# Constant matmuls in TensorE's pauses of the last stage of an attention and delta-rule block

## The chip, the cores and the metric

One Trainium2 chip, 8 cores, one program on all of them. Each core computes 128 of the 1024 tokens of the output. The metric is the device time in microseconds of the slowest core. In the profile, PE is TensorE's matmuls and PEld its weight loads, DVE is VectorE, ACT is ScalarE, POOL is GpSimd, SP the engine that issues most DMAs.

## The reference

One block of a model with 1024 tokens, width 1024 and 256 context tokens. Two branches read the same normalised input, their outputs are gated, added and projected, and a gated feed-forward layer follows.

```
q, k, v     = mla_query(...), mla_key_value(...)          # 8 heads, softmax attention
o_mla       = attend(q, [k, k_ctx], [v, v_ctx])
of, ob      = chunk_gated_delta(forward), chunk_gated_delta(backward)   # 4 delta heads, recurrence over chunks
o_dn        = gated_rmsnorm(of + ob, z, g_dn_out)
y_a         = o_mla @ w_o_mla
y_b         = o_dn  @ w_o_dn
y           = (sigmoid(gate_a) * y_a + sigmoid(gate_b) * y_b) @ w_out
x           = x + gt1 * rmsnorm(y, g_post_mix)
u           = modulate(rmsnorm(x, g_pre_ffn), sh2, sc2)
x           = x + gt2 * rmsnorm((silu(u @ w_g) * (u @ w_u)) @ w_ffn_out, g_post_ffn)    # hidden width 2816
```

## The kernel before

Every engine walks the same list, `PLAN`, that the function `plan()` writes once: a step has a key such as `("yb", 0)` and, where TensorE writes PSUM for it, the banks from which its bank is taken in turn. An engine does its own share of each step in the order of the list and meets the others only at semaphores: `filled` waits for TensorE's result, `drained` for its reader, and `take` makes TensorE wait until the bank that it is about to write has been read. So the order on each engine is the order of the list, and a step that waits holds all that is behind it on its engine.

The end of the list, which the change touches, runs in this order on TensorE:

- The recurrence of the delta heads. `kt`, `ks`, `x`, `su` are its four products for a unit; `qs`, `oks`, `ox` and `o` (line L1785, helper `four`) make the output of the core's own tile from the two states `Sown` and `SF`. A helper `filler()` slips in, one at a time, products that wait for nothing there: `z` and `g` (L1801) and at last `("ya", 0)` and `("ya", 1)`, the output product of the attention heads (L2061, `ps<-slots,kqo`), each for 512 of 1024 columns.
- `dnorm`: ScalarE and VectorE normalise and gate the heads' output `osb`. `yT` (L1792) transposes it to `ynT`, `("yb", 0)` and `("yb", 1)` (L2061, `ps<-slots,ynT`) are the second output product. VectorE gates and adds both into `merged` (rows name it `gates`).
- `mT` (L1792) transposes `merged`, `("y", 0)` and `("y", 1)` multiply with `w_out` (L1817).
- `res1` on VectorE and ScalarE: the first residual, the norm and the modulation, into `tmp`. `u2T` (L1792) transposes that. The feed-forward layer follows: `fg` and `fu` (L1817) for i = 0 to 10, each 24 matmuls of one 1 MB piece of weights, VectorE's product `hb` (L1745), its transpose `hT` (L1792), and then `fo` (L2093).

The weights from `("o", 0)` on are multiplied in two parts, a high one and a rest, so that one product takes three matmuls. The parts are made once for each piece: ScalarE copies the piece to `whi` (L1254), VectorE subtracts to get `wlo` (L1725); one `split()` in the plan stands for both. A piece lies in one of four slots of `slots`, which SP fills by DMA from `wring` (L772). The next load into a slot is issued when the piece there has been split, and a part's buffer is free when TensorE has read what was in it four pieces earlier. The order in VectorE's queue for the last `fu`: the `wlo` of piece `("fo", 2)` stands ahead of `hb`.

TensorE's float32 matmuls take two passes, and each pass has a record of its own in the profile: four matmuls of 128x512 are eight records.

Of the kernel before, what the change touches and what calls it, by code (L numbers as in the profile page):

```python
# [28 lines left out]
DH, DK = 4, 128  # L29
GRID_W, ROPE_BASE = 64, 10000.0  # L30
FF = 2816
NFF = FF // P
# [87 lines left out]
def plan():  # L120
# [171 lines left out]
    def split():  # L292
        if splits:
            n = splits.pop(0)
            add(("high", n))
            add(("split", n))
# [15 lines left out]
    for entry in scan([8]):  # L312
        add(*entry)
        filler()
    while fillers:
        filler()
    add(("zg",))
    for kind in ("qs", "oks", "ox"):
# [1 line left out]
            add((kind, u), B if kind != "qs" else A)  # L320
    add(("o",), B)
    add(("dnorm",))
    split()
    add(("yT",), A)
    split()
# [28 lines left out]
    add(("res2",))  # L354
    return out


PLAN = plan()

# [90 lines left out]
def hybrid_block(nc, xg, xo, wring, wck, wukv, cols, tri_in, lev_in, rope_in, flag_in, b_mod, g_post_mix, g_pre_ffn,  # L450
# [9 lines left out]
    with stack:  # L460
# [294 lines left out]
        def state_ready(eng, u):  # L755

            if u in (1, 11):
                drained(eng, ("su", u - 1))
            else:
                eng.wait_ge(s_SF, min(u - 1, 8) if u < NF else 8)  # L760
# [1001 lines left out]
        def _(pe):  # L1762
# [12 lines left out]
            def four(key, pairs, transpose=False):  # L1775
# [9 lines left out]
                            mm = pe.matmul(at, l, r, start=(n == 0), stop=(n == len(ops) - 1))  # L1785
                full(key, mm)

            def transposes(key, sources, rows=P, cols=P):

                b = take(key)  # L1790
                for q, a in enumerate(sources):
                    mm = pe.transpose(ps[0:rows, b, q * cols:(q + 1) * cols], a, ident)  # L1792
                full(key, mm)
# [32 lines left out]
            for key, _ in PLAN:  # L1826
# [148 lines left out]
                elif kind == "dec":  # L1975
                    u = key[1]
                    pe.wait_ge(s_lg, u + 1)
                    b = take(key)
                    full(key, pe.matmul(ps[:, b, :], tGT if u < NF else tLT, lg[:, u % 2].rearrange("p h n -> p (h n)"), start=True, stop=True))
                elif kind == "kk":  # L1980
                    u = key[1]
                    four(key, lambda h: [(kseg(u, h), kseg(u, h))])
                elif kind == "kq":
                    u = key[1]
                    four(key, lambda h: [(kseg(u, h), qT[:, h])])
                elif kind == "mod2":
                    j = key[1]
                    pe.wait_ge(s_rowsel, 1)
                    pe.wait_ge(s_part, j + 1)
                    b = take(key)  # L1990
                    for a in range(2):
                        i = 2 * j + a
                        mm = pe.matmul(ps[0:NROW, b, 0:CW], rowsel[:, NROW - 1 - i:2 * NROW - 1 - i], part[:, j % 2, a],
                                       start=(a == 0), stop=(a == 1))
                    full(key, mm)
                elif kind in ("z", "g"):
                    project(key, own_u, [key])
                elif kind in ("tr0", "tr1"):
                    u = key[1]
                    if kind == "tr0":  # L2000
                        if u == GROUPS[0][0]:
                            first_done(pe)
                        if u == GROUPS[1][0]:
                            prep_done(pe)
                    else:
                        drained(pe, ("h0", u))
                    four(key, lambda h: V[:, u, h], transpose=True)
                elif kind in ("w0", "w1"):
                    u = key[1]
                    n = ORDER.index(u)  # L2010
                    if kind == "w0":
                        pe.wait_ge(s_ul[n % 4], 16 * (n // 4 + 1))
                    drained(pe, ("tr" + kind[1], u))
                    four(key, lambda h: [(Ul[:, n % 4, h], VT[:, n % 4, h])])
                elif kind in ("h0", "h1"):
                    u = key[1]
                    n = ORDER.index(u)
                    drained(pe, ("w" + kind[1], u))
                    four(key, lambda h: [(Wt[:, n % 4, h], V[:, u, h])])
                elif kind == "kt":  # L2020
                    four(key, lambda h: kseg(key[1], h), transpose=True)
                elif kind in ("ks", "oks"):
                    u = key[1]
                    state_ready(pe, u)
                    S = {11: SB, OWN_F: Sown}.get(u, SF)
                    four(key, lambda h: [(kseg(u, h), S[:, h])])
                elif kind in ("x", "ox"):
                    u = key[1]
                    n = CHAIN.index(u)
                    drained(pe, ("h1", u))  # L2030
                    if u in (0, 10):
                        pe.wait_ge(s_vld[n % 2], 16 * (n // 2 + 1))
                        r = vld
                    else:
                        drained(pe, (kind.replace("x", "ks"), u))
                        r = rr
                    four(key, lambda h: [(V[:, u, h], r[:, n % 2, h])])
                elif kind == "su":
                    u = key[1]
                    n = CHAIN.index(u)  # L2040
                    drained(pe, ("kt", u))
                    drained(pe, ("x", u))
                    four(key, lambda h: [(kst[:, n % 2, h], vn[:, n % 2, h])])
                elif kind == "qs":
                    state_ready(pe, key[1])
                    S = Sown if key[1] == OWN_F else SF
                    four(key, lambda h: [(qT[:, h], S[:, h])])
                elif kind == "o":
                    for u in (OWN_F, OWN_B):
                        drained(pe, ("ox", u))  # L2050
                    pe.wait_ge(s_QK, 2)
                    nf, nb = CHAIN.index(OWN_F) % 2, CHAIN.index(OWN_B) % 2
                    four(key, lambda h: [(QK[:, 0, h], vn[:, nf, h]), (QK[:, 1, h], vn[:, nb, h])])
                elif kind in ("ya", "yb"):
                    c = key[1]
                    if kind == "yb":
                        drained(pe, ("yT",))
                    w = wide(landed(pe, ("o" + kind[1], c)), DH)
                    b = take(key)
                    for k in range(DH):  # L2060
                        mm = pe.matmul(ps[:, b, :], (oaT if kind == "ya" else ynT)[:, k], w[:, k], start=(k == 0), stop=(k == DH - 1))  # L2061
                    full(key, mm)
                elif kind == "yT":
                    pe.wait_ge(s_yn, 1)
                    transposes(key, [osb[:, 0, h] for h in range(DH)])
                elif kind == "mT":
                    pe.wait_ge(s_merged, key[1] + 1)
                    transposes(key, [merged[:, (4 * key[1] + q) * P:(4 * key[1] + q + 1) * P] for q in range(4)])
                elif kind == "y":
                    for c in range(2):  # L2070
                        drained(pe, ("mT", c))
                    project_parts(key, mT, [("o", 2 * key[1]), ("o", 2 * key[1] + 1)])
                elif kind == "u2T":
                    pe.wait_ge(s_u2, key[1] + 1)
                    transposes(key, [tmp[:, (4 * key[1] + q) * P:(4 * key[1] + q + 1) * P] for q in range(4)])
                elif kind in ("fg", "fu"):
                    for c in range(2):
                        drained(pe, ("u2T", c))
                    project_parts(key, u2T, [key])
                elif kind == "hT":  # L2080
                    i = key[1]
                    drained(pe, ("fu", i))
                    transposes(key, [hb[:, i % 2, q * P:(q + 1) * P] for q in range(2)])
                elif kind == "fo":
                    i = key[1]
                    drained(pe, ("hT", i))
                    banks = [take(("f", c)) for c in range(2)] if i == 0 else banks
                    w = parts(("fo", i), 2)
                    for a in range(2):
                        k = 2 * i + a  # L2090
                        for c in range(2):
                            for m, (x, y) in enumerate(CROSS):
                                mm = pe.matmul(ps[:, banks[c], :], hT[:, x, k], w[y][:, a, c * 512:(c + 1) * 512],  # L2093
                                               start=(k == 0 and m == 0), stop=(k == NFF - 1 and m == 2))
                            if k == NFF - 1:
                                full(("f", c), mm)
                    if i < NFF // 2 - 1:
                        mm.then_inc(s_fo, 1)
# [59 lines left out]
```

## Time and profile before

| | |
|---|---|
| median of 3 runs | 749.93 us (735.8, 749.93, 750.66) |
| the profiled execution | 733.06 us |
| its span on the slowest core (core 5) | 731.2 us |
| spans of the cores | 718.0 to 731.2 us |
| PE busy | 632.6 us (87%) |
| DVE, ACT busy | 446.8 us (61%), 313.9 us (43%) |
| mean granted TensorE clock, core 5 | 0.942 |

PEclk in the profile is the granted clock: 1.00 is 2.4 GHz and 0.50 is 1.2 GHz; a value between is a stretch that holds some of both. Times in rows count from the start of the core's own span.

### The profile page before, as it was taken

Reading aid. Unit: us, or ns where it says so; the run is one execution under the profiler, and the core shown is the slowest. Engines: PE = TensorE matmul, PEld = TensorE weight load, DVE = VectorE, ACT = ScalarE, POOL = GpSimd, SP = SyncE. Lnnn points to the kernel's source line nnn. Section 1 sums busy time; section 2 is a strip of 40 time slices with the busy share of each in tenths; the row PEclk is TensorE's granted clock in tenths of the full one; section 3 lists DMA queues with packets and bytes.
Section 4 is the critical chain, followed back from the end, with each engine's and each line's share of the span. In section 5 each row is a group of like instructions: output and inputs, shape, how many; then the busy total and the mean of one; then the engine's idle time right before and its main releaser. Section 6 shows DMA issues by size and latency. Waiting matters only on the chain.

```text
span 731.2 us, 9673 instructions; the slowest of 8 cores (718.0 to 731.2 us)
## 1 busy us (share of the span) xinstructions
PE 632.6 (87%) x3618; PEld 515.7 (71%) x3618; DVE 446.8 (61%) x749; ACT 313.9 (43%) x510; POOL 90.8 (12%) x105
## 2 busy tenths in 40 slices
PE   4488799999898999998868899998998684999796
PEld 1137789888786874565535699988985564999785
DVE  0468754886776633454898406775543647788864
ACT  0457622743144547345445433222111336677662
POOL 0000000000000001320796300132210002000000
PEclk9879999999999999999879899999999797899899
DMA  8986073064645341424200183311347375899970
GB/s 255 321 289 232 0 230 116 1 209 151 205 156 230 116 152 56 180 86 85 64 1 12 46 240 101 89 57 30 130 143 260 106 277 221 258 336 341 345 274 29
DMA packets 50497, 117.53 MB, mean 161 GB/s; under 512 B 16816, under 2 KB 35428, under 8 KB 39188
## 3 DMA queue, kind: packets, MB, share of 16 engines
q1 hardware_dynamic: 49876, 113.77, 46.5%
q0 software_dynamic: 288, 2.62, 1.1%
q8 instruction: 30, 0.49, 0.3%
q10 hardware_dynamic: 288, 0.52, 0.2%
q14 instruction: 15, 0.12, 0.1%
HBM read 108.99 MB, written 7.42 MB: 159 GB/s over the span
## 4 chain that ended last, share of the span: by engine, by line
PE 64%; DVE 11%; DMA 11%; ACT 8%; issue 5%; SPq 2%; DVEq 0%; ACTq 0%
PE ps L1885 16%; PE ps L1785 13%; PE ps L1801 6%; DMA slots<-wring 6%; PE ps L2093 4%; PE ps L1817 4%; DMA xu<-xg 4%; PE ps L1792 2%; PE ps L2061 2%; PE ps L1833 2%; PE ps L1781 2%; PE ps L1940 2%; PE ps L1959 2%; PE ps L1973 2%; PE ps L1947 2%
## 5 line engine op out<-in xcount | busy, mean ns | idle before, releaser
L1725 DVE TENSOR_TENSOR wlo<-slots,whi 128x2048 fp32r<-128x2048 f32 x36 | 82.4, 2291 | 25.5 <-ACT whi L1254 25.3
L1254 ACT ACTIVATE whi<-slots 128x2048 fp32r<-128x2048 f32 x37 | 70.7, 1917 | 28.1 <-DMA slots<-wring 15.9
L1817 PE MATMUL ps<-whi,mT 128*128 128x256 f32 x416 | 78.7, 291 | 3.1 <-DVE mT L1731 1.5
L1885 PE MATMUL ps<-x_hi,wvk 128*128 128x434 f32 x192 | 69.9, 364 | 0.0
L1817 PEld LDWEIGHTS ps<-whi,mT 128*128 128x128 f32 x416 | 66.9, 198 | 3.6 <-DVE mT L1731 1.9
L1885 PE MATMUL ps<-x_hi,slot_lo 128*128 128x434 f32 x192 | 68.9, 359 | 0.0
L1885 PE MATMUL ps<-x_lo,wvk 128*128 128x434 f32 x192 | 68.9, 359 | 0.0
L1817 PE MATMUL ps<-wlo,mT 128*128 128x256 f32 x208 | 60.0, 289 | 0.0
L918 POOL TENSOR_TENSOR lg<-tri,gU 128x512 f32<-128x512 f32 x13 | 13.7, 1053 | 311.8 <-DVE kqo L1445 287.8
L1552 DVE SCALAR_TENSOR_TENSOR QK<-slots,scb,QK 128x256 f32<-128x256 f32 x112 | 45.0, 477 | 0.0
L1801 PE MATMUL ps<-slots,uo 128*128 128x256 f32 x192 | 42.8, 380 | 0.1
L1817 PEld LDWEIGHTS ps<-wlo,mT 128*128 128x128 f32 x208 | 41.1, 198 | 0.0
L1833 PE MATMUL ps<-slots,scb 128*2 128x256 f32 x128 | 30.6, 402 | 10.2 <-DMA slots<-wring 10.2
L1801 PEld LDWEIGHTS ps<-slots,uo 128*128 128x128 f32 x192 | 35.9, 190 | 4.9 <-issue 0.4
L1885 PEld LDWEIGHTS ps<-x_hi,slot_lo 128*128 128x128 f32 x192 | 36.1, 188 | 1.9
L1885 PEld LDWEIGHTS ps<-x_hi,wvk 128*128 128x128 f32 x192 | 36.2, 188 | 1.7
L1885 PEld LDWEIGHTS ps<-x_lo,wvk 128*128 128x128 f32 x192 | 36.1, 188 | 1.7
L1603 DVE TENSOR_TENSOR Wt<-ps,levels 128x512 f32<-128x512 f32 x26 | 17.9, 690 | 29.6 <-PE ps L1785 29.6
L1833 PEld LDWEIGHTS ps<-slots,scb 128*2 128x2 f32 x128 | 11.1, 88 | 29.4 <-issue 13.9
L1218 ACT ACTIVATE VT<-ps 128x512 f32<-128x512 f32 x26 | 14.9, 608 | 39.0 <-PE ps L1781 38.8
L1863 PE MATMUL ps<-wck_hi,x_hi 128*128 128x304 f32 x80 | 26.1, 326 | 5.8 <-ACT t L1025 3.5
L2093 PE MATMUL ps<-whi,hT 128*128 128x512 f32 x88 | 29.0, 413 | 0.0
(270 smaller groups left out, 1333.1 us busy)
## 6 DMA issues: line engine op xcount, KB each, us to landing
slots<-wring SPq DMA_DIRECT2D x85, 1024.0 KB, 7.7
xu<-xg SPq DMA_DIRECT2D x8, 651.0 KB, 23.2
d_U<-Ub SPq DMA_DIRECT2D x13, 256.0 KB, 2.3
Ul<-d_U SPq DMA_DIRECT2D x13, 256.0 KB, 3.2
vld<-d_vt SPq DMA_DIRECT2D x13, 256.0 KB, 3.6
m<-d_mod POOLq DMA_DIRECT2D x1, 2048.0 KB, 9.2
wck_raw<-wck SPq DMA_DIRECT2D x1, 1216.0 KB, 27.2
d_vt<-levels SPq DMA_DIRECT2D x4, 256.0 KB, 8.2
```

Source lines behind the costliest of these rows:

```text
L1218: act.activation(VT[:, n % 4], heads(b), ACT.Copy).then_inc(s_read[b], 1)
L1254: act.activation(whi[n % NHI][:], w, ACT.Copy).then_inc(s_hi, 1)
L1552: own.mark(dve.scalar_tensor_tensor(out=part[:, j % 2, a], in0=w, scalar=scb[:, k, 0:1], in1=part[:, j % 2, a], op0=ALU.mult, op1=ALU.add))
L1603: dve.tensor_tensor(Wt[:, n % 4], heads(b), lev.unsqueeze(1).broadcast_to([P, DH, P]), ALU.mult).then_inc(s_read[b], 1)
L1725: dve.tensor_tensor(wlo[n % NLO][:], slot(SPLITS[n]), whi[n % NHI][:].bitcast(F32), ALU.subtract).then_inc(s_lo, 1)
L1785: mm = pe.matmul(at, l, r, start=(n == 0), stop=(n == len(ops) - 1))
L1801: mm = pe.matmul(ps[:, b, c * CW:(c + 1) * CW], stationary(k), w[:, k], start=(k == 0), stop=(k == KD - 1))
L1817: mm = pe.matmul(ps[:, b, c * CW:(c + 1) * CW], stationary[:, x, k], w[y][:, k], start=(k == 0 and m == 0), stop=(k == KD - 1 and m == 2))
L1833: mm = pe.matmul(ps[0:2, b, 0:CW], scb[:, k], w[:, k], start=(k == 0), stop=(k == KD - 1))
L1863: mm = pe.matmul(ps[:, b, 0:CKW], (x_hi, x_lo)[x][:, k, t * TW + 1:t * TW + 1 + P], (wck_hi, wck_lo)[y][:, k], start=(k == 0 and m == 0), ...
L1885: mm = pe.matmul(ps[:, b, 0:XCH], w[y][:, k], (x_hi, x_lo)[x][:, k, XCH * c:XCH * (c + 1)], start=(k == 0 and n == 0), stop=(k == KD - 1 a ...
L2093: mm = pe.matmul(ps[:, banks[c], :], hT[:, x, k], w[y][:, a, c * 512:(c + 1) * 512], start=(k == 0 and m == 0), stop=(k == NFF - 1 and m = ...
```

## The change

Two edits. In `plan()`, the loop that empties the list of fillers leaves one, and one more `filler()` stands after `dnorm`. In TensorE's program, a function `idle(key)` issues a number of matmuls that the table `IDLE` gives for seven steps, 18 in all. Each multiplies the identity matrix with four constant triangles of 128 columns (512 columns) and writes the PSUM bank that the step is about to write; the step's own first matmul then overwrites it. They stand behind `take(key)`, which moves ahead of the step's own waits, and ahead of these waits.

```diff
@@ plan() @@
     for entry in scan([8]):
         add(*entry)
         filler()
-    while fillers:
+    while len(fillers) > 1:
         filler()
     add(("zg",))
...
     add(("o",), B)
     add(("dnorm",))
+    filler()
     split()
     add(("yT",), A)
@@
+IDLE = {("qs", OWN_F): 2, ("yb", 0): 1, ("mT", 0): 1, ("y", 0): 1, ("u2T", 0): 9, ("fg", 0): 1, ("hT", NFF // 2 - 1): 3}
@@ TensorE @@
+            def idle(key):
+
+                b = FILL[key][0]
+                for _ in range(IDLE.get(key, 0)):
+                    pe.matmul(ps[:, b, :], ident, tri[:, 2:].rearrange("p n q -> p (n q)"), start=True, stop=True)
...
                 elif kind == "qs":
+                    take(key)
+                    idle(key)
                     state_ready(pe, key[1])
...
                 elif kind in ("ya", "yb"):
                     c = key[1]
+                    w = wide(landed(pe, ("o" + kind[1], c)), DH)
+                    b = take(key)
+                    idle(key)
                     if kind == "yb":
                         drained(pe, ("yT",))
-                    w = wide(landed(pe, ("o" + kind[1], c)), DH)
-                    b = take(key)
...
                 elif kind == "u2T":
+                    take(key)
+                    idle(key)
                     pe.wait_ge(s_u2, key[1] + 1)
```

`mT`, `y`, `fg`, `fu` and `hT` get the same two lines as `u2T`.

TensorE's order around the end of the recurrence, before. `SF,kqo` ahead of `rr,V` is the recurrence's `("ks", 8)`, `Sown,kqo` the first `qs`, `tri,osb` is `yT`, `slots,kqo` are the two `ya`, `slots,ynT` the two `yb`.

```order
L1781 MATMUL ps<-tri,kqo 128x128 x4
L2061 MATMUL ps<-slots,kqo 128x512 x4
L1785 MATMUL ps<-SF,kqo 128x128 x4
L2061 MATMUL ps<-slots,kqo 128x512 x4
L1785 MATMUL ps<-rr,V 128x128 x4
L1785 MATMUL ps<-vn,kst 128x128 x4
L1785 MATMUL ps<-Sown,kqo 128x128 x4
...
L1785 MATMUL ps<-vn,QK 128x128 x8
L1792 MATMUL ps<-tri,osb 128x128 x4
L2061 MATMUL ps<-slots,ynT 128x512 x8
L1792 MATMUL ps<-tri,gates 128x128 x8
L1817 MATMUL ps<-whi,mT 128x256 x2
```

The same place on TensorE in the changed kernel; `ps<-tri 128x512` are the constant matmuls.

```order
L1784 MATMUL ps<-tri,kqo 128x128 x4
L2073 MATMUL ps<-slots,kqo 128x512 x4
L1788 MATMUL ps<-SF,kqo 128x128 x4
L2073 MATMUL ps<-slots,kqo 128x512 x4
L1788 MATMUL ps<-rr,V 128x128 x4
L1788 MATMUL ps<-vn,kst 128x128 x4
L1795 MATMUL ps<-tri 128x512 x2
L1788 MATMUL ps<-Sown,kqo 128x128 x4
...
L1788 MATMUL ps<-vn,QK 128x128 x8
L1801 MATMUL ps<-tri,osb 128x128 x4
L1795 MATMUL ps<-tri 128x512
L2073 MATMUL ps<-slots,ynT 128x512 x8
L1795 MATMUL ps<-tri 128x512
L1801 MATMUL ps<-tri,gates 128x128 x8
L1795 MATMUL ps<-tri 128x512
L1826 MATMUL ps<-whi,mT 128x256 x2
```

Both `slots,kqo` groups stand where they stood, inside the recurrence: the loop over `scan([8])` calls `filler()` after each of its steps and has taken both before the edited line is reached. What is new in the order is the constant matmuls.

TensorE between the last `fu` and the first `fo` in the changed kernel. `tri,hb` are the transposes `hT` 9 and `hT` 10; before, they stand in one row of four.

```order
L1826 MATMUL ps<-wlo,mT 128x256
L1801 MATMUL ps<-tri,hb 128x128 x2
L1795 MATMUL ps<-tri 128x512 x3
L1801 MATMUL ps<-tri,hb 128x128 x2
L2115 MATMUL ps<-whi,hT 128x512 x2
```

Three constant matmuls now stand between the two, and `hT` 10 comes behind them.

## Rows read from the trace of the kernel before

**Rows 1.** Spans and mean granted clock of three cores

```profile
core 0: 727.8 us, clock 0.950
...
core 5: 731.2 us, clock 0.942
core 6: 730.9 us, clock 0.940
```

**Rows 2.** Core 5 by stretch: from:to, length; busy time; PEclk; DMA share; GB/s

```profile
564.80:570.70 5.90, 5.88 (x27) 5.88 (x28) 3.17 (x11) 0.00 (x0) 0.00 (x0) 0.50 0.07 26
580.60:587.80 7.20, 6.51 (x11) 2.93 (x12) 4.59 (x2) 2.96 (x3) 0.00 (x0) 0.53 0.96 335
587.80:595.80 8.00, 5.33 (x18) 2.47 (x17) 4.06 (x6) 1.19 (x2) 0.00 (x0) 1.00 1.00 375
607.60:611.70 4.10, 0.00 (x0) 0.00 (x0) 3.25 (x2) 1.04 (x4) 3.66 (x1) 1.00 1.00 396
619.40:625.30 5.90, 5.90 (x28) 5.90 (x29) 4.49 (x2) 3.10 (x4) 0.00 (x0) 0.50 0.22 50
687.70:690.20 2.50, 0.02 (x1) 0.00 (x0) 1.50 (x2) 1.22 (x1) 0.00 (x0) 1.00 1.01 321
691.60:697.00 5.40, 5.37 (x14) 4.30 (x15) 2.96 (x3) 1.14 (x3) 0.00 (x0) 0.50 0.98 376
```

**Rows 3.** Timeline of core 5, PE: start, us, what, [idle before <- releaser]

```profile
564.82 2.08 PE L1785 MATMUL ps<-Sown,kqo 128*128 128x128 f32 x8 [2.42 <-DVE SF L1647]
...
580.59 0.79 PE L1792 MATMUL ps<-tri,osb 128*128 128x128 f32 x4 [3.83 <-DVE osb L1674]
...
582.06 9.97 PE L2061 MATMUL ps<-slots,ynT 128*128 128x512 f32 x16 [0.69 <-ACT ynT L1237]
...
593.62 0.66 PE L1792 MATMUL ps<-tri,gates 128*128 128x128 f32 x4 [1.14 <-DVE gates L1687]
...
595.80 0.48 PE L1817 MATMUL ps<-whi,mT 128*128 128x256 f32 x2 [1.53 <-issue]
...
615.87 1.97 PE L1792 MATMUL ps<-tri,tmp 128*128 128x128 f32 x8 [8.28 <-DVE tmp L1711]
619.37 0.77 PE L1817 MATMUL ps<-whi,mT 128*128 128x256 f32 x2 [1.53 <-DVE mT L1731]
...
691.63 0.69 PE L1792 MATMUL ps<-tri,hb 128*128 128x128 f32 x2 [3.92 <-DVE hb L1745]
```

**Rows 4.** Core 5, the price of a 512-column pass at either clock

```profile
551.62 3.60 PE L2061 MATMUL ps<-slots,kqo 128*128 128x512 f32 x8
...
583.93 0.34 PEld L2061 LDWEIGHTS ps<-slots,ynT 128*128 128x128 f32 x1 [0.52 <-issue]
584.78 0.34 PEld L2061 LDWEIGHTS ps<-slots,ynT 128*128 128x128 f32 x1 [0.52 <-issue]
```

**Rows 5.** Core 5, the heads' output arrives at VectorE

```profile
576.80 0.69 DVE L1669 TENSOR_TENSOR osb<-osb,ps 128x512 f32<-128x512 f32 x1 [2.16 <-PE ps L1785]
```

**Rows 6.** The same stretch on core 0 and its clock

```profile
565.37 1.16 PE L1785 MATMUL ps<-Sown,kqo 128*128 128x128 f32 x8 [2.43 <-DVE SF L1647]
...
575.15 0.69 DVE L1669 TENSOR_TENSOR osb<-osb,ps 128x512 f32<-128x512 f32 x1 [2.16 <-PE ps L1785]
...
565.30:575.10 9.80, 8.01 (x64) 7.45 (x64) 6.31 (x20) 0.00 (x0) 0.00 (x0) 1.00 0.04 16
```

**Rows 7.** The same stretch on core 6

```profile
564.57 2.08 PE L1785 MATMUL ps<-Sown,kqo 128*128 128x128 f32 x8 [2.42 <-DVE SF L1647]
...
575.37 0.69 DVE L1669 TENSOR_TENSOR osb<-osb,ps 128x512 f32<-128x512 f32 x1 [2.16 <-PE ps L1785]
```

**Rows 8.** Core 5 by stretch in the feed-forward layer, columns as in Rows 2

```profile
630.90:645.00 14.10, 14.10 (x120) 14.10 (x119) 11.94 (x9) 10.93 (x10) 0.00 (x0) 1.00 0.95 309
645.00:687.70 42.70, 42.70 (x358) 42.48 (x356) 36.27 (x28) 29.79 (x29) 0.00 (x0) 1.00 1.00 339
```

**Rows 9.** Core 5, what ends the pause ahead of the last `hT`

```profile
687.01 1.91 ACT L1254 ACTIVATE whi<-slots 128x2048 fp32r<-128x2048 f32 x1 [1.17 <-DMA slots<-wring]
...
688.95 2.29 DVE L1725 TENSOR_TENSOR wlo<-slots,whi 128x2048 fp32r<-128x2048 f32 x1 [1.00 <-ACT whi L1254]
691.16 0.42 DVE L1745 TENSOR_TENSOR hb<-ps,sg 128x256 f32<-128x256 f32 x1
```

**Rows 10.** Core 5, VectorE around the first `u2T`

```profile
618.58 0.69 DVE L1731 TENSOR_TENSOR mT<-ps,mT 128x512 fp32r<-128x512 f32 x1 [0.16 <-ACT mT L1279]
620.30 4.49 DVE L1725 TENSOR_TENSOR wlo<-slots,whi 128x2048 fp32r<-128x2048 f32 x2 [1.04 <-ACT whi L1254]
```

## Prediction before the run

> **What bounds the kernel now.** I read the spans first: core 5 ends last and core 6 stands 0.3 us behind it, core 0 three microseconds [rows 1]. A gain counts only as far as the slowest core has it, so every term below is asked of core 5 and of core 6. Then the granted clock by stretch on core 5, from the end of the recurrence on. Besides a last stretch when TensorE has ended, it shows four stretches at 0.50, which is 1.2 GHz: around 564.8 to 570.7, 580.6 to 587.8, the end of the pause before u2T up to 625.3, and 690.2 to 697.0 [rows 2]. Each of them begins in or just behind one of TensorE's pauses, and the timeline gives the pauses: 2.42 us before the first qs, 3.83 before yT, 0.69 before yb, 1.14 and 1.53 around mT, 8.28 before u2T, 1.53 before fg, 3.92 before the last hT [rows 3]. The pause at u2T began at full clock, 4.1 us of it passed so, and only then the clock fell [rows 2]. So the reader is to see two things in each place: how much matmul work follows at half rate, and whether TensorE's own work sets the end there. The second is not always so. From 645 to 687.7 TensorE is busy throughout, yet the loads run at 339 GB/s with all DMA engines full [rows 8], and the pause that follows is ended by a chain that starts at a load: the load lands, ScalarE splits, VectorE splits, and only then VectorE makes hb [rows 9]. In that layer two resources are within some per cent of each other.
>
> **The first edit.** It moves nothing. The order of both kernels shows both ya products inside the recurrence, where they were. Its price is 0, and so is its gain: the 3.83 us before yT stay bare, and I expect the clock to fall there as before. Moving take ahead of the other waits costs 0 as well: each of these banks was read long before, and the wait was there already.
>
> **The price of a constant matmul.** Eight passes of 512 columns took 3.60 us at full clock, two to a matmul; from one start to the next that is about 0.43, so 0.86 us for each matmul; at half clock the loads of weights stand 0.85 us apart, so 1.70 [rows 4]. No row shows a product of constants; I take these rows as its price, since its shape is the same, and the rivals treat what it does to the clock.
>
> **Before qs, 2 matmuls.** 1.72 us in a pause of 2.42: no delay. Core 0 had the same pause and kept 1.00; from its first qs to the arrival of the heads' output took it 575.15 - 565.37 = 9.78 us [rows 6]. Core 5 needed 576.80 - 564.82 = 11.98 [rows 3, 5], core 6 10.80 [rows 7]. With 0.7 us left of the pause I expect core 0's value everywhere: -2.2 on core 5, -1.0 on core 6, 0 on core 0. All that follows waits for this output, the loads of POOL too, so the gain passes on.
>
> **Before yb, 1 matmul.** The clock is low there (0.53), so it takes 1.70 us in a pause of 0.69 [rows 2, 3]: yb starts 1.0 us late. The work done at half rate up to the same rise is smaller by 0.5 us' worth, so the end of yb moves by +0.5. Bounds: +1.0 if the rise is put off too; -1.2 if a busier TensorE brings the rise forward by some 3 us. I take +0.5, as nothing in the rows shows the rise moving.
>
> **Around mT and y, 2 matmuls.** The one before mT delays its first transposes by 0.86, and 1.14 us of waiting stand behind them; the one before y lies in 1.53 us [rows 3]. Full clock on core 5 there already (1.00 from 587.8 to 595.8 [rows 2]). 0 us, bounds 0 and +0.3.
>
> **Before u2T and fg, 10 matmuls.** Nine take 7.74 us of 8.28, if the clock holds, and it is high when they start. Then the eight transposes (1.97 us at half clock) run like those of mT, four in 0.66 [rows 3], and VectorE's last step before fg, at 618.58 [rows 10], comes about 0.7 us earlier, the splits at 620.30 some 0.55. The one before fg, 0.86 us, fits into 1.53. Then fg runs at full rate: 5.9 us at half clock were 2.9 us' worth of work [rows 2]. If TensorE set the end of the layer, that would be -3.6 in all. It does not: the last hb waits for the stream of loads. What moves the stream is the earlier splits (0.55) and its slack early on: 14.1 us at 309 GB/s where 339 was to be had is 14.1 x (1 - 309/339) = 1.25 us of room [rows 8]. So -1.8, bounds -0.6 and -3.6. The rest goes into a longer pause before the last hT.
>
> The Trainium skill, "DMA: Bandwidth & Descriptors" (its table of limits at the top), gives about 358 GB/s as the limit of a core's HBM reads. By it the stream would need 42.7 x 339/358 = 40.4 us for the last stretch, 2.3 us less, TensorE would set the end and most of the 3.6 would be kept; the row's 339 with engines full is what I go by.
>
> **Before the last hT, 3 matmuls.** The pause becomes 3.92 + 3.6 - 1.8 = 5.7 us, of which three matmuls cover 2.6; about 3 us stay bare. A bare 2.42 was followed by a fall on cores 5 and 6 and not on core 0 [rows 3, 6, 7]; 3.92 by one on core 5. Held, the clock would save half of the 5.4 us of fo at 0.50 [rows 2], -2.7; nothing speaks for a sure hold or a sure fall. I take -1.3, bounds 0 and -2.7.
>
> **The sum.** Core 5: -2.2 + 0.5 - 1.8 - 1.3 = -4.8, so 726.4. Core 6: -1.0 + 0.5 - 1.8 - 1.5 (its pause is 1 us shorter, the cover better) = -3.8, so 727.1. Core 0, with the shorter low stretches, gains less but stands at 727.8 and ends near 726. The slowest is then at 727.1: -4.1 us from a span of 731.2. The profiled execution took 733.06, 1.9 more than its span, and becomes 729.0. It is 16.9 us below the median of the runs, 749.93, and 2.7 below the lowest, 735.8. Set against the median the forecast is 745.8 us.
>
> **The rivals.**
>
> Everything is kept: the stream follows TensorE (-3.6) and the clock holds into fo (-2.7). Core 5 gets -8.0, core 6 about -6.8, and then core 0 or 3 sets the end near 724: -7, 743. For it: VectorE and ScalarE are far from full in the layer; against it, the loads' 1.00. Chance 0.14.
>
> Nothing is kept behind yb: the stream sets the end at its old distance from u2T, and the clock falls in the last pause. Core 6 then gets -1.0 + 0.5 - 0.6 = -1.1: 748.8. For it: rows 8 and 9. Chance 0.19.
>
> Slower: constant matmuls keep TensorE busy and do not hold its clock. Then at u2T the clock falls after 4.1 us, when 4.8 of nine are done; the other 4.2 take 1.70 each, 7.1 us, and u2T starts at 607.6 + 4.1 + 7.1 = 618.8 instead of 615.87, 2.9 late. Everything behind it, the splits and their loads too, waits for that. With 1.0 at yb and 0.2 at fg that is +4.1: 754. It decides from a fall in the first 7 us of the nine. Against it: in no row did the clock fall while TensorE was busy. Chance 0.08.
>
> **How the numbers follow.** The forecast has 0.59, with an own range of 743.5 to 748. A run can tell about 2% (15 us) from no change, and no case comes near: within 2% has 0.94; 0.04 for faster and 0.02 for slower stand for what no row shows. The cases span 743 to 754. The three runs do not lie together, though: 735.8 against 749.93 and 750.66, and the median of the next three may stand at either. At the lower level the forecast is 735.8 - 4 = 732, and 728.8 with everything kept. The range must take in both levels: 728.5 to 752.
>
> **What would show it.** In the changed kernel's profile: PEclk 1.00 from the first qs to the heads' output and 9.8 us between them on each core; nine constant matmuls of 0.86 us ending just before u2T, and 1.00 from there to the last fg; a pause before the last hT longer than the 3.92 us, with matmuls in its first 2.6; the low stretch at yT and yb still there, with one constant matmul of 1.7 us in it; both ya inside the recurrence. I am wrong if the layer ends 3 us or more earlier relative to fg's start (then it was TensorE's), or if constants run at half clock.

## The result and the profile after

The changed kernel took 731.1 us (median of four executions: 730.75, 730.93, 731.27, 744.57) against 742.87 us for the kernel before in the same series (735.71, 735.8, 749.93, 750.66). Some executions of either kernel are disturbed on one die and about 2% longer; ratios here leave them out, medians hold them, and so my 745.8 us, set against a median of that kind, stands 15 us above the 731.1. The ratio is 0.9935, interval 0.9906 to 0.9964, which is 4.8 us of 735.8 (2.6 to 6.9 by the interval); I had forecast 4.1. The profiled execution took 730.75 us, 2.3 less than the 733.06 before it, against 729.0 forecast.

The page of the changed kernel, slowest core, and the spans by core (compare [rows 1]):

```profile
span 728.9 us, 9745 instructions; the slowest of 8 cores (711.9 to 728.9 us)
PE 639.2 (88%) x3654; PEld 515.3 (71%) x3654; DVE 445.2 (61%) x749; ACT 313.5 (43%) x510; POOL 91.3 (13%) x105
...
PEclk9779999999999999999888899999999999999999
```

```profile
core 0: 718.7 us, clock 0.963
core 1: 728.9 us, clock 0.956
...
core 5: 727.6 us, clock 0.956
```

Core 1 is now the last. A core's span also depends on when its recurrence ends, which differs by up to 13 us from core to core. So I compare stages, each measured from one event of the timeline to the next and averaged over the eight cores; the stages add up to the time from the first `qs` to the end of the kernel.

| us, mean of 8 cores | before | after | difference |
|---|---|---|---|
| first `qs` to the heads' output at VectorE | 11.02 | 9.81 | -1.21 |
| start of `yT` to start of `yb` | 1.68 | 2.62 | +0.94 |
| `yb` | 9.26 | 8.01 | -1.25 |
| `y` (of it waiting inside) | 12.62 (0.38) | 12.89 (0.84) | +0.27 |
| end of `y` to `u2T` | 8.24 | 8.25 | +0.01 |
| `u2T` to `fg` | 3.50 | 2.85 | -0.65 |
| `fg` to the last `hT` | 71.34 | 70.56 | -0.78 |
| last `hT` to the last `fo` | 32.47 | 30.40 | -2.07 |
| first `qs` to the end | 164.28 | 159.55 | -4.73 |

The sum agrees with the measured 4.8 us. The rest of the way, three stages, did not move.

Core 1 of the changed kernel by stretch, columns as in [rows 2]:

```profile
565.40:575.20 9.80, 8.01 (x64) 7.45 (x64) 6.32 (x20) 0.00 (x0) 0.00 (x0) 1.00 0.05 18
579.00:582.10 3.10, 3.06 (x7) 1.88 (x8) 2.29 (x1) 2.52 (x3) 0.00 (x0) 0.50 0.87 328
582.10:589.00 6.90, 6.90 (x17) 3.04 (x16) 3.74 (x4) 0.49 (x1) 0.00 (x0) 1.00 0.98 322
...
602.60:606.00 3.40, 3.40 (x19) 3.40 (x18) 3.40 (x3) 3.05 (x2) 0.26 (x1) 0.50 0.94 284
...
608.70:616.30 7.60, 7.60 (x19) 3.30 (x18) 6.04 (x7) 4.11 (x9) 2.31 (x1) 1.00 0.81 289
619.10:625.00 5.90, 5.90 (x49) 5.90 (x50) 5.04 (x3) 4.77 (x4) 0.00 (x0) 1.00 0.15 26
...
645.00:684.00 39.00, 39.00 (x329) 39.00 (x328) 32.81 (x26) 27.36 (x25) 0.00 (x0) 1.00 1.00 339
687.90:691.00 3.10, 3.10 (x5) 1.17 (x4) 2.63 (x2) 1.62 (x2) 0.00 (x0) 0.50 0.98 346
691.00:694.40 3.40, 3.40 (x15) 2.40 (x14) 2.93 (x3) 1.10 (x3) 0.00 (x0) 0.96 0.98 352
```

The two stretches at `qs` and at `fg` that stood at 0.50 in [rows 2] are at 1.00. The one at `yT` is still at 0.50 but ends after 3.1 us on this core and on two others; on the other five it lasts until 5.1 to 6.1 us behind the start of `yT`. Two are new to me: 602.6 to 606.0, and 687.9 to 691.0, where TensorE is doing nothing but constant matmuls at half clock.

Another one has gone that the rows of core 5 did not show. On cores 0 and 2 of the kernel before, `y` took 13.2 us and waited for nothing inside; the clock fell just behind its start. Core 0, first TensorE's row, then by stretch:

```profile
593.24 0.48 PE L1817 MATMUL ps<-whi,mT 128*128 128x256 f32 x2 [1.53 <-issue]
...
594.20:597.60 3.40, 3.40 (x18) 3.40 (x18) 0.32 (x1) 1.91 (x1) 0.00 (x0) 0.50 0.68 272
597.60:605.00 7.40, 7.40 (x64) 7.40 (x64) 6.61 (x4) 6.18 (x5) 0.00 (x0) 1.00 0.44 151
```

With the constants around `mT` and `y`, five cores have 11.75 us, and the other three wait for a load.

Core 1 of the changed kernel in its timeline, TensorE's rows and one of VectorE:

```profile
562.88 1.88 PE L1795 MATMUL ps<-tri 128*128 128x512 f32 x4
565.46 1.16 PE L1788 MATMUL ps<-Sown,kqo 128*128 128x128 f32 x8 [0.71 <-DVE SF L1650]
...
579.95 1.91 PE L1795 MATMUL ps<-tri 128*128 128x512 f32 x2
581.66 7.25 PE L2073 MATMUL ps<-slots,ynT 128*128 128x512 f32 x16
...
608.62 7.89 PE L1795 MATMUL ps<-tri 128*128 128x512 f32 x18
...
614.82 1.41 DVE L1714 SCALAR_TENSOR_TENSOR tmp<-tmp,stat,m 128x512 f32<-128x512 f32 x2 [0.52 <-ACT stat L973]
...
616.35 1.04 PE L1801 MATMUL ps<-tri,tmp 128*128 128x128 f32 x8
```

The prices of a constant were right: nine take 7.7 us from 608.62 to 616.35, 0.86 each, and the one before `yb` at half clock takes 1.7 (579.95 to 581.66).

On core 1, the slowest, the nine were too many. `u2T` follows them without a pause, 1.53 us behind the start of VectorE's last step (614.82). On core 5 it follows the same step by 0.81 us:

```profile
613.79 1.42 DVE L1714 SCALAR_TENSOR_TENSOR tmp<-tmp,stat,m 128x512 f32<-128x512 f32 x2 [0.52 <-ACT stat L973]
614.60 1.34 PE L1801 MATMUL ps<-tri,tmp 128*128 128x128 f32 x8 [0.38 <-DVE tmp L1714]
```

So they delayed core 1 by 0.7 us there.

### The profile page after: what moved, and what is told of

Its sections match the earlier page's. It is cut to its first block, busy times and chain, and to the rows that moved or that the text cites. A ratio compares the mean times of both kernels' runs of the same rounds, so it can differ in the third digit from the quotient of the medians.

```text
span 728.9 us, 9745 instructions; the slowest of 8 cores (711.9 to 728.9 us)
## 1 busy us (share of the span) xinstructions
PE 639.2 (88%) x3654; PEld 515.3 (71%) x3654; DVE 445.2 (61%) x749; ACT 313.5 (43%) x510; POOL 91.3 (13%) x105
## 3 DMA queue, kind: packets, MB, share of 16 engines
q0 software_dynamic: 288, 2.62, 1.1%
## 4 chain that ended last, share of the span: by engine, by line
PE 61%; DMA 13%; DVE 12%; ACT 8%; issue 4%; SPq 2%; DVEq 0%; ACTq 0%
PE ps L1894 16%; PE ps L1788 12%; DMA slots<-wring 8%; PE ps L1810 6%; PE ps L2115 4%; DMA xu<-xg 4%; PE ps L1801 2%; PE ps L1842 2%; DVE wlo L1728 2%; PE ps L1784 2%; PE ps L1795 2%; PE ps L1949 2%; ACT whi L1257 2%; PE ps L1968 2%; PE ps L1982 2%
## 5 line engine op out<-in xcount | busy, mean ns | idle before, releaser
L1894 PE MATMUL ps<-x_hi,slot_lo 128*128 128x434 f32 x192 | 68.9, 359 | 0.0
L1894 PE MATMUL ps<-x_lo,wvk 128*128 128x434 f32 x192 | 68.9, 359 | 0.0
L1172 ACT ACTIVATE prow<-ps,negm 128x512 f32<-128x512 f32 (+1 forms) x24 | 14.5, 613 | 31.1 <-DVE negm L1508 31.1
```

Source lines behind the costliest of these rows:

```text
L1894: mm = pe.matmul(ps[:, b, 0:XCH], w[y][:, k], (x_hi, x_lo)[x][:, k, XCH * c:XCH * (c + 1)], start=(k == 0 and n == 0), stop=(k == KD - 1 a ...
```

## The experiments

Ten kernels were run, in three series, each with its own runs of the kernel before. Line numbers in rows are those of the kernel concerned. "The pause ahead of the last `hT`" is counted here from the end of the last `fu`.

**Parts alone: u2T with fg, and qs.** Of the table only the named entries are kept.

```diff
-IDLE = {("qs", OWN_F): 2, ("yb", 0): 1, ("mT", 0): 1, ("y", 0): 1, ("u2T", 0): 9, ("fg", 0): 1, ("hT", NFF // 2 - 1): 3}
+IDLE = {("u2T", 0): 9, ("fg", 0): 1}     # e1
+IDLE = {("qs", OWN_F): 2}                # e2
```

> The changed kernel with only the constants before u2T (9) and fg (1); the 8 others are left out. If the stream of loads sets the end of the feed-forward layer: from the first fg to the last hT some 70 to 73 us on each core as in the kernel before, though TensorE's own work in it takes 65.5 instead of 67.5; gain over the kernel before 0.7 to 1.5 us (0.1 to 0.2%), and fo is at half clock at its start again (32 to 33 us). If TensorE sets the end there: first fg to last hT 2 us shorter than before on each core and a gain of 2.7 us or more (0.4%). In both, fg follows u2T after 2.9 us instead of 3.5.

> The changed kernel with only the two constants before qs; the 16 others are left out. From the first qs to the heads' output 9.8 us on every core, if the constants hold the clock, against 9.8 to 12.0 before. If this gain passes on: 1.2 us on the mean core, 2 us on a core that was slowest because of it (0.2 to 0.3%). If the loads of o2 take it back: the wait of y for them grows by as much, and the time is that of the kernel before. The other three low stretches are as in the kernel before.

e1 measured 0.9965 (0.9951 to 0.998). From `u2T` to `fg` 2.86 us, from `fg` to the last `hT` 69.65 where before had 71.34: the layer kept 1.7 of the 2.0 us by which TensorE's own work fell. The pause ahead of the last `hT` was 4.15 and `fo` took 32.47 as before. From the first `qs` to the end it was 162.16, 2.1 less. That lies between my two cases: 68.8 to 70.5 us for the layer is below the 70 to 73 of the first on five cores, and the gain does not reach the 2.7 us of the second. e2 measured 0.9964 (0.9946 to 0.9982). All cores had 9.78 to 9.79 us from `qs` to the output (9.78 to 12.01 before), and 1.25 less to the end. Both parts work, and each by the stage it stands in.

**hb first, and the loads in another order.** In e3 the split of the piece `("fo", 2)` is put behind the last `hb`, so that VectorE makes `hb` earlier. In e4 the slots that the first splits free are not refilled before `("yb", 1)`, and then with the pieces of `y` first.

```diff
 # e3, plan()
             add((kind, i), A)
-            split()
+            if (kind, i) != ("fg", NFF // 2 - 1):
+                split()
+        if i == NFF // 2 - 1:
+            split()
 # e4, SP
-                    freed.setdefault(last_use(names[before]), []).append(n)
+                    use = last_use(names[before])
+                    freed.setdefault(("yb", 1) if use in (("split", 0), ("split", 1)) else use, []).append(n)
+            freed["yb", 1].sort(key=lambda n: names[n][0] != "o")
```

> The changed kernel with one split moved: the parts of piece fo 2 are made behind the last hb instead of ahead of it, on ScalarE and VectorE. If the pause before the last hT is the queue on VectorE (hb behind a split that waits for a load), it shrinks from 3.4 to 7.4 us to 1 to 3 (three constants take 2.6 of it now and become its length), and the time falls by 2 to 4 us (0.3 to 0.5%) against the changed kernel. If the loads set the end anyway, the same wait turns up a few pieces later in fo, which grows from 30.4 to 33 or more, and the time stays.

> The changed kernel with two loads of SP in another order: those of fg 0 and fu 0 are issued behind the ones of o 2 and o 3 instead of ahead. If y waits for o 2 because its load stands behind these two, the wait inside y (0 to 2.6 us, 0.84 on the mean core) goes to 0 on all cores and the clock no longer falls in it; gain up to 2.6 us on a core that had it, 0 to 1 on the median of runs. If it stands behind the 2.5 MB of m2 and xin instead, the wait stays. The first fg could wait for its own load then; there are 10 us of room.

e3 measured 0.9913 (0.9887 to 0.994), and 158.18 us from the first `qs` to the end, 1.4 less than the changed kernel where I expected 2 to 4. The pause shrank from 5.05 to 4.08 us, and it did not end with `hb`. Core 5, its slowest, in the timeline:

```profile
683.96 0.42 DVE L1743 TENSOR_TENSOR hT<-ps,hT 128x256 fp32r<-128x256 f32 x1
684.29 0.41 DVE L1751 TENSOR_TENSOR hb<-ps,sg 128x256 f32<-128x256 f32 x1
684.43 2.84 PE L1798 MATMUL ps<-tri 128*128 128x512 f32 x6 [1.90 <-DVE hT L1743]
...
687.11 0.38 PE L1804 MATMUL ps<-tri,hb 128*128 128x128 f32 x2
```

`hb` is ready at 684.70. The constants waited for VectorE's read of the bank, began at 684.43, and `hT` had to wait for them until 687.11: 2.4 us that the filling itself costs, on each of the eight cores.

e4 measured 0.991 (0.988 to 0.994). The waiting inside `y` is 0.00 on every core, where the changed kernel had 2.64, 2.06 and 2.06 us on cores 1, 0 and 7, and `y` takes 11.75 everywhere. What it removed is to be seen on core 1 of the changed kernel:

```profile
596.92 1.92 ACT L1257 ACTIVATE whi<-slots 128x2048 fp32r<-128x2048 f32 x1 [5.13 <-DMA slots<-wring]
598.87 2.29 DVE L1728 TENSOR_TENSOR wlo<-slots,whi 128x2048 fp32r<-128x2048 f32 x1 [6.29 <-ACT whi L1257]
601.31 0.47 PE L1826 MATMUL ps<-whi,mT 128*128 128x256 f32 x2 [2.64 <-DVE wlo L1728]
```

The load lands late, ScalarE splits, VectorE splits, TensorE waits 2.64 us; 1.3 us later the clock falls to 0.50 for 3.4 us. Core 6 of the kernel before had 2.14 us of this wait, without a fall behind it; I had no term for it.

**The first edit, made to work.** The move of `("ya", 1)` behind `dnorm` happens here, since the loop over `scan([8])` no longer takes the last filler.

```diff
     for entry in scan([8]):
         add(*entry)
-        filler()
+        if len(fillers) > 1:
+            filler()
```

> The changed kernel with the first edit made to work: the loop over the last unit of the recurrence leaves one filler, so the second ya product does stand behind dnorm, in TensorE's pause before yT. If the pause is what puts the clock down, it stays up through yT and yb: yb takes 6.9 us and not 7.2 to 8.8, the constant in front of it 0.9 and not 1.7. The recurrence loses 3.6 us of TensorE work, of which 1 to 2 us were on its path. Against it: o 1 can be loaded only behind the second ya, 20 us later than now, and o 2 behind it on SP; I expect y to wait 2 to 6 us for them (0.8 now). Sum: 0 +- 2 us against the changed kernel.

Its five executions took 733.66 to 763.85 us, median 750.96. Only the first of these figures can be set against the kernel before, 733.12 to 734.14, so no interval can be given. The slowest span was 731.8, and from the first `qs` to the end it took 164.92, 5.4 more than the changed kernel. The pause is filled and the clock holds: `yb` takes 7.12 us on every core. But on core 1 the second `ya` ends at 578.68, where in the changed kernel it ended at 560.19. Its slot comes free some 18 us later, and the loads behind it are late. Core 1:

```profile
575.08 3.60 PE L2074 MATMUL ps<-slots,kqo 128*128 128x512 f32 x8
...
579.07 0.66 PE L1802 MATMUL ps<-tri,osb 128*128 128x128 f32 x4 [0.40 <-DVE osb L1678]
580.42 7.12 PE L2074 MATMUL ps<-slots,ynT 128*128 128x512 f32 x16
588.88 1.91 ACT L1258 ACTIVATE whi<-slots 128x2048 fp32r<-128x2048 f32 x1 [8.52 <-DMA slots<-wring]
590.83 2.29 DVE L1729 TENSOR_TENSOR wlo<-slots,whi 128x2048 fp32r<-128x2048 f32 x1 [8.85 <-ACT whi L1258]
...
594.57 1.11 PE L1802 MATMUL ps<-tri,gates 128*128 128x128 f32 x4 [6.16 <-DVE gates L1691]
```

ScalarE waits 8.52 us for the piece, VectorE behind it, and the gating of `merged` stands behind VectorE's split, so `mT` waits 6.16 us. From the end of `yb` to `y` it is 10.24 us instead of 3.78. The clock then falls here instead (by stretch, PEclk is the third number from the right):

```profile
580.40:587.60 7.20, 7.20 (x18) 3.34 (x18) 1.57 (x1) 0.00 (x0) 0.00 (x0) 1.00 0.97 406
...
594.50:598.00 3.50, 3.10 (x10) 1.96 (x10) 2.16 (x5) 1.19 (x2) 0.00 (x0) 0.50 0.89 353
```

So the edit as described would have been a loss against the changed kernel. The place that the product left shows a fall too: PEclk on core 1 is 0.50 from 560.6 to 564.0, ahead of the first `qs`, and six of the eight cores have one there.

**Without the three constants at the last hT.**

```diff
-... ("fg", 0): 1, ("hT", NFF // 2 - 1): 3}
+... ("fg", 0): 1}
```

> The changed kernel without the three constants before the last hT. If they pay by holding the clock: fo takes 32 to 33 us on most cores instead of 30.4, and the time rises by 1.5 to 2 us. If they cost on the cores that end last, because they start late (behind the read of their bank) and delay the last hT: the pause there falls from 7.3 to about 5 us, fo rises by 2, and the time stays within 1 us of the changed kernel.

e6 measured 0.996 (0.9943 to 0.9976), not apart from the changed kernel's interval. `fg` to the last `hT` 69.39 instead of 70.56, `fo` 31.75 instead of 30.40, from the first `qs` to the end 159.58 and 159.55. The three constants gave back 1.35 us of clock. The 1.2 us that the layer is longer with them are only in part their delay. `hT` starts 1.23 us behind the end of `hb` on core 1 of the changed kernel, 0.93 on core 5, at most 0.2 on the others: 0.36 in the mean, and 0.10 in e6. The other 0.9 us lie ahead of `hb`, on VectorE and in the loads, where no constant stands; the kernels e9, e5 and e4 with the same three constants have 69.78, 69.98 and 70.20. So what the three are worth on balance is not settled by e6. How they delay `hT`, core 1 of the changed kernel:

```profile
684.88 2.29 DVE L1728 TENSOR_TENSOR wlo<-slots,whi 128x2048 fp32r<-128x2048 f32 x1 [1.17 <-ACT whi L1257]
...
687.09 0.42 DVE L1740 TENSOR_TENSOR hT<-ps,hT 128x256 fp32r<-128x256 f32 x1
687.56 4.54 PE L1795 MATMUL ps<-tri 128*128 128x512 f32 x6 [2.75 <-DVE hT L1740]
...
690.29 0.42 DVE L1748 TENSOR_TENSOR hb<-ps,sg 128x256 f32<-128x256 f32 x1
...
691.94 0.38 PE L1801 MATMUL ps<-tri,hb 128*128 128x128 f32 x2
```

The bank that the constants write is last read by VectorE's half of an earlier `hT`, and that read stands behind a split. So the pause was bare for 2.75 us, the clock fell, the constants ran at half of it until about 691.3 and were through at 692.1, and `hT` began 1.2 us after `hb` was ready (690.71).

**Putting it together.** e7 has the edits of e3 and e4 and, in place of the three constants, two ahead of the last `hT` in a bank that has long been read. e8 has in addition no split on GpSimd (VectorE makes that piece's `wlo`), and six constants instead of nine before `u2T`.

```diff
 # e7, TensorE, kind "hT"
-                    take(key)
-                    idle(key)
+                    if i == NFF // 2 - 1:
+                        drained(pe, ("y", 0))
+                        for _ in range(2):
+                            pe.matmul(ps[:, 6, :], ident, tri[:, 2:]..., start=True, stop=True)
 # e8, besides
-POOL_SPLITS = (SPLITS.index(("fu", 0)),)
+POOL_SPLITS = ()
-... ("u2T", 0): 9 ...
+... ("u2T", 0): 6 ...
```

> The changed kernel with three things: the loads of fg 0 and fu 0 behind those of o 2 and o 3; the split of piece fo 2 behind the last hb; and before the last hT two constants in place of three, in the bank of y 0, which was read long ago, so that they wait for nothing. If the constants' own wait and length set the pause in the run with hb ahead, the pause before the last hT is 2.3 to 2.7 us on every core (it was 2.9 to 5.0 there) and the clock holds into fo (30.4 us). From the first fg to the last hT 68 us on each core. Time 3 to 4 us below the run with hb ahead alone if both gains add: about 0.983 of the kernel before.

> The kernel of the run before this one, with the one split that GpSimd makes given to VectorE, and six constants before u2T in place of nine. The traces show VectorE's sum of one column (128x1) in this pause at 2.8 to 3.9 us, ending within 0.05 us of GpSimd's subtraction, where it takes 0.15 us elsewhere. If the subtraction holds VectorE up, the sum takes 0.15 us and the pause before u2T falls from 8.2 to about 6 us, since VectorE's own 2.3 us for the split come between; 1.5 to 2 us of gain. If not, the pause keeps its 8.2 us or grows by the 2.3.

e7 measured 0.9872 (0.9831 to 0.9913), 723.04 us against 733.81, where I had expected 0.983. Its core 6, the slowest:

```profile
680.96 1.88 PE L2110 MATMUL ps<-tri 128*128 128x512 f32 x4
...
683.69 0.42 DVE L1753 TENSOR_TENSOR hb<-ps,sg 128x256 f32<-128x256 f32 x1
...
684.16 0.44 PE L1806 MATMUL ps<-tri,hb 128*128 128x128 f32 x2 [1.31 <-DVE hb L1753]
```

The constants follow the last product at once, `hT` follows `hb` at once, and the pause is 3.32 us here. It is 1.77 on five cores, where `hb` was ready before the constants ended and `hT` waited 0.1 to 1.0 us for them; in the mean `hT` starts 0.37 us behind `hb`. The clock held on all (`fo` 30.36).

e8 measured 0.9832 (0.9815 to 0.9848), 721.53 us; its interval lies clear of the changed kernel's, not of e7's. Its gain over e7 is 2.6 us in the mean from the first `qs` to the end, and 2.4 of them lie between `y` and `u2T` (8.57 to 6.14). The cause shows in a VectorE instruction on one column (that e8 also has three constants fewer there does not matter for it, since `u2T` waited for VectorE in both). First the kernel before, core 5, then e8, core 1:

```profile
606.20 5.06 POOL L907 TENSOR_TENSOR wlo<-slots,whi 128x2048 fp32r<-128x2048 f32 x1 [27.12 <-ACT whi L1254]
...
608.45 2.83 DVE L1696 TENSOR_TENSOR stat<-stat 128x1 f32<-128x1 f32 x1 [1.56 <-ACT gates L1264]
611.31 0.29 ACT L1268 ACTIVATE stat<-stat,eps 128x1 f32<-128x1 f32 x1 [3.00 <-DVE stat L1696]
```

```profile
604.96 0.15 DVE L1704 TENSOR_TENSOR stat<-stat 128x1 f32<-128x1 f32 x1
605.14 0.29 ACT L1276 ACTIVATE stat<-stat,eps 128x1 f32<-128x1 f32 x1 [0.92 <-DVE stat L1704]
```

The sum over 128x1 takes 0.15 us alone, on all eight cores of e8. Beside GpSimd's subtraction, which ends at 611.26, it ends at 611.28.

**Without the constant before yb, and twelve before u2T.**

```diff
-IDLE = {("qs", OWN_F): 2, ("yb", 0): 1, ("mT", 0): 1, ("y", 0): 1, ("u2T", 0): 9, ...
+IDLE = {("qs", OWN_F): 2, ("mT", 0): 1, ("y", 0): 1, ("u2T", 0): 9, ...                  # e9
+IDLE = {("qs", OWN_F): 2, ("yb", 0): 1, ("mT", 0): 1, ("y", 0): 1, ("u2T", 0): 12, ...   # e10
```

> The change without the one constant ahead of yb. If that matmul costs nothing on balance (later start of yb by 0.9 us, earlier end of the low-clock stretch), the ratio to the kernel before is that of the changed kernel, 0.9935, within 0.001, and from the start of yT to the end of yb passes the same time, 10.6 us mean over the cores. If, as I had written, it costs 0.5 us, yT to the end of yb is 10.1 or less and the kernel is 0.5 us faster. If it brings the rise of the clock forward, yb's own 16 passes take 9.3 us again, as before, and 1.7 from yT to yb: 10.9 or more.

> Twelve constants before u2T in place of nine. Nine took 7.6 us of an 8.25 us pause; twelve would take about 10.2 us at full clock, so u2T starts 2.0 us later than its release, and everything behind it, the splits and their loads too: +2.0 us to the changed kernel, some 733 where that stands at 731. If the stream of loads is so far from the layer's end that it does not matter, only part of it shows, under 1 us.

e9 measured 727.18 us at the median. The ratio, 726.3, 726.58 and 727.79 us against 733.41 and 733.95 for the kernel before, is 0.991, from too few for an interval. From `yT` to the start of `yb` 1.89 us, `yb` 9.16: 11.05 in all, where the changed kernel has 10.63. So the constant does bring the rise forward and saves 0.4 us up to the end of `yb`. It does not keep it: `y` takes 12.08 without it and 12.89 with it, and the waits for loads inside it are 0.25 and 0.84. The other kernels with this constant and the old order of loads point the same way: 0.54 us of these waits in e3 and 0.88 in e6, against 0.38, 0.06 and 0.00 in the kernel before, e1 and e2. That fits loads that land at their own time and take back what an earlier `yb` gains; no run tests it. By the end of `y` the constant has cost 0.4 us here, and e9 is no slower than the changed kernel. Whether it is really faster, these executions do not settle.

e10 measured 745.33 at the median; the two that count for a ratio are 729.94 and 731.28, level with the changed kernel. `u2T` starts 10.14 us behind `y`; averaged over cores 0 to 5, which have a mean clock of 0.96 as in the changed kernel, this is 2.0 more, and the time to the end is 159.85 against 159.78. The layer gave back half of it: `fg` to the last `hT` took 69.86 there against 70.84, the last pause 4.4 against 5.3. The other half came ahead of `u2T` and has nothing to do with the twelve: 0.35 us up to the end of `yb` and 0.43 in `y`, where this execution waited less, and 0.1 between `u2T` and `fg`. So a later start of `fg` is passed on in part; one half of it did not reach the end of the layer.

## Why the prediction came out as it did

The size of the change was near (4.8 us against 4.1, with an interval of 2.6 to 6.9). Several steps were not, and they cancelled, which is luck. The time itself, 731.1, lies 15 us below the forecast and outside its own range of 743.5 to 748; the full range, 728.5 to 752, holds it because it was drawn for both levels, with 732 at the lower one. And the two cores that I priced did not set the end, core 1 did.

- **The first edit is empty**: right. Both `ya` stay in the recurrence and the low stretch at `yT` stays. e5 shows that the move, had it happened, would have cost about 5 us; the prediction said nothing of that.
- **Price of a constant** 0.86 and 1.70 us: right. That constants hold the clock, which my slower rival denied: shown by e1, e2 and the rows from 608.7 to 616.3 at 1.00.
- **qs, -2.2 on core 5 and -1.0 on core 6**: right; core 5 went from 11.98 to 9.79 and core 6 from 10.80 to 9.95. The other constants in the table do nothing to this stage (e2).
- **yb, +0.5**: wrong in sign, though inside the bounds +1.0 and -1.2. I had taken that the rise is not moved. It moved: from `yT` to the end of `yb` it is 0.3 less than before in the mean, 0.55 on core 5, and 0.4 less than in e9.
- **mT and y, 0**: this step failed twice, by what I left out. `y` waits for a load, 2.64 us on core 1, and a fall of the clock follows. [Rows 3] show core 5, which had no such wait. Core 6, which I also counted on, had 2.14 us of it before. I priced two cores from the rows of one. And the two constants were worth something: the fall at the start of `y` that core 0 shows above stood on 8 of 24 cores of the kernels without them (2 before, 2 in e1, 4 in e2) and cost about 1.5 us each time. In the changed kernel, e3, e4 and e6 to e9, 56 cores, the clock fell in `y` on three, each behind a wait of 2.6 us or more inside it; it is not the constants at `qs`, which e2 has, nor the one at `yb`, which e9 lacks. That is -0.37 in the mean against the kernel before, and the longer waits hide it.
- **u2T and fg, -1.8**: on the mean -0.65 and -0.78, so -1.4; without the constants at `hT` it is -0.64 and -1.69 (e1), so -2.3. The reading of it, that loads and not TensorE set the end, is borne out in part. The last pause still ends with a split that waited for its load, and the stretch at 339 GB/s is unchanged. TensorE's own work from `fg` to the last `fu` fell by 2.0 us, 67.47 to 65.51; 0.8 of it came through here but 1.7 in e1, and of e10's delay one half was given back. In e1 the end followed TensorE more than my reading had it; by how much it does is open. The Trainium skill, "DMA: Bandwidth & Descriptors" ("Specifications"), has about 358 GB/s as the limit of a core's HBM reads. Over these long stretches the stream got 339, in the kernel before and after, and 338 in e8; over 4.1 us [rows 2] show 396. On cores 1 and 5 the layer kept nothing (72.86 and 72.78 us, before 72.05 and 72.26).
- **Moving `take` ahead costs 0, because each of these banks was read long before**: this reason failed. It holds for the other six places, where no row of the constants shows a wait. At the last `hT` the read stands behind a split in VectorE's queue, and TensorE waited 2.75 us for it. Without constants behind it the wait costs nothing (e6 has `take` ahead too, and `hT` 0.10 us behind `hb`). With them it delays `hT` by 0.3 us in the mean and by 1.2 on core 1, which ends last.
- **The last hT, -1.3**: `fo` gained 2.07, towards the bound of -2.7. On core 1 too the clock was up again at about 691.3, before `hT` at 691.94. Against e6, which lacks only these three, it is 1.35 of gain and 0.3 of delay, a net of -1.1. A delay was no part of my bounds, and the pause that I took to be 3 us bare behind the constants was bare ahead of them.

Of my two marks for being wrong, the first did not come (the layer ended 0.8 us earlier relative to `fg`, not 3). The second did in one place: constants at half clock ahead of `hT` on cores 1 and 5. "Everything is kept" did not come, though e1 kept most of what it had to give in the layer. In "nothing is kept" the sum has a slip: the slowest span goes from 731.2 to 729.8, which is 1.4 and not 1.1.

Open: why the layer differs by 4 us from core to core (68.9 to 72.9) with the same program, and why `hb` came 0.9 us earlier in e6. Both are as large as what single constants are worth, and each kernel has one profiled execution.

## What to carry to other kernels

A filling instruction needs the same care as a real one: ask what its destination waits for, and whether the engine that reads that destination is behind other work. Fill from a resource that nobody waits for, directly behind the last real product, and stop before the release (e7 against e3: `hT` 0.37 us behind `hb` in the mean, instead of 2.4). Twelve constants at `u2T`, or nine on the core whose pause was short, held the real work up. Where a change makes an engine earlier, look on every core, not only on the slowest, for the load that is next in line.

## What the runs showed of the hardware

A VectorE sum of 128x1 took 2.83 us (3.92 in e4 on core 0, below) and 0.15 us without GpSimd at work. On every core of every kernel in which GpSimd makes this piece, it took 1.2 to 3.9 us and ended 0.01 to 0.03 us behind GpSimd's subtraction of 128x2048.

```profile
603.97 4.52 POOL L912 TENSOR_TENSOR wlo<-slots,whi 128x2048 fp32r<-128x2048 f32 x1 [27.19 <-ACT whi L1259]
...
604.59 3.92 DVE L1701 TENSOR_TENSOR stat<-stat 128x1 f32<-128x1 f32 x1 [1.96 <-ACT gates L1269]
```

The Trainium skill, "SBUF — State Buffer" (section on the two separate sides), says that the port pair which the two engines share is locked for a whole instruction and the loser waits; an operation with two SBUF inputs on VectorE is named there, against a GpSimd operation that reads SBUF. Both are of this kind here (`stat` and `stat`, `slots` and `whi`), and the trace agrees.

One constant matmul, put into a low stretch, was followed by an earlier rise: the low stretch in `yb` on core 1 ended at 582.1, 3.1 us behind the start of `yT`, where on core 5 of the kernel before it ended 7.2 us behind it [rows 2]. In e9, without that matmul, core 5 had these rows:

```profile
579.00:582.10 3.10, 2.38 (x3) 1.18 (x4) 2.42 (x2) 2.38 (x2) 0.00 (x0) 0.50 1.03 433
582.10:591.70 9.60, 9.27 (x26) 4.27 (x24) 4.89 (x6) 0.87 (x2) 0.00 (x0) 0.88 1.00 356
```

The second stretch holds some more of the low clock, 0.88 in the mean. The constant does not bring the rise forward on every core. From the start of `yT` to the end of `yb`, 28 of the 48 cores of the six kernels with it (changed, e3, e4, e6, e7, e8) took under 10.2 us, and none of the 32 without it (before, e1, e2, e9).

A wait of 2.64 us inside `y` was followed by a fall, as the pause of 2.42 had been on cores 5 and 6 [rows 3, 7] and not on core 0 [rows 6]; waits of 2.06 (cores 0 and 7 of the changed kernel) and of 2.14 us (core 6 before) were not. On cores 0 and 2 of the kernel before, pauses of 1.14 and 1.53 us close together were followed by one.
